# A decoder layer on eight cores: twelve of twenty query and gate slots split into three products, and the decay and rotation steps moved from GpSimd to VectorE

## The chip, the cores and the metric

One Trainium2 chip, all eight cores, one launch. Each core computes 64 of the 512 tokens of the output and reads all weights (about 200 MB). The metric is the device time in microseconds of the slowest core; a measurement is the median of several executions. The profile is of one further execution, read on its slowest core, core 7.

## The reference

One layer, depth 1, fp32, 512 tokens of width 2048. The part that matters:

```python
u = rms_norm(h, attn_norm[l])
gq, gk, gv, gg, ga, sq, sk, sv = split_cols(u @ w_in[l])      # 512, 512, 1024, 1024, 16, 1024, 128, 128 columns
o_gla = gla_group(gq, gk, gv, gg, ga, w_a_up[l], b_a_up[l], gla_norm[l])
o_swa = swa_sink_group(sq, sk, sv, sinks[l], positions)
h = h + jnp.concatenate([o_gla, o_swa], axis=-1) @ w_out[l]
h = h + conv_ffn(rms_norm(h, ffn_norm[l]), w_gate[l], w_up[l], conv_w[l], conv_b[l], w_down[l])
return rms_norm(h, final_norm)
```

In `gla_group` the decay is log_sigmoid(ga @ w_a_up + b_a_up) / 16, summed over chunks of 64 tokens; the keys are scaled by exp of the negative sum and the queries by exp of the sum; the output is normed and multiplied by silu(gg). `swa_sink_group` turns queries (16 heads of 64) and keys (2 heads) by rotary angles and attends over a window of 128 with a sink for each head. `conv_ffn` is silu(causal conv of width 3 over x @ w_gate) * (x @ w_up) @ w_down with 5632 inner columns.

## The kernel before, in words

**Work of a core.** A core has a window of 512 tokens that ends with its own 64. For keys, values and decay the whole window is worked on (`uT_hi`, `uT_lo`: 16 tiles of 128 x 512). For queries, output gates, the output projection and the feed-forward part only Q = 66 rows are (64 own and 2 before them for the convolution): `uf` ("query_rows"), 16 tiles of 128 x 66.

**Slots.** All weights are cut into 188 slots of 128 x (4 x 512) fp32, 1 MB each, worked through in a fixed order: 0 to 3 the keys of the linear attention (W_GK), 4 to 7 narrow ones (W_SM: window keys and values), 8 to 15 the window queries (W_SQ), 16 to 19 the queries of the linear attention (W_GQ), 20 to 27 the output gates (W_GG), 28 to 31 the tokens themselves (W_XT, "attended"), 32 to 39 the values (W_GV), 40 to 55 the output projection (W_WO), then eleven blocks of gate, up and down slots (W_FFN). `s = 4 * slot + tile` is the clock of the program: each engine walks s from 0 and does, at written-out values of s (the table of `S_...` constants), the small steps beside the products. An engine does its list strictly in order.

**Products.** A slot is either split or direct. Split: the fp32 weight `raw` is copied by ScalarE to `whi` (L714, `split_hi`), a rounded fp32r value, and VectorE writes the rest, `low` = raw - whi, over the raw data (L988, `split_lo`); both are done in pieces, of half a slot (128 x 1024) up to slot 47. TensorE then makes three fp32r products, hi*hi, lo*hi and hi*lo (`three`, L1327 to L1329). Direct (the set `DIRECT`: slots 8 to 27 and all gate slots): one fp32 matmul on the raw data (L1376, L1382, L1388 for slots 8 to 27, L1429 for gates), which the profile shows as two records. A direct slot needs nothing of ScalarE or VectorE.

**Where pieces go.** There are two `whi` buffers of two halves each up to slot 27, a third from slot 28. `PLACE` gives each piece the half that comes free first, `FREE_AFTER` the piece whose use frees it, and `SPLIT_AT` the s at which ScalarE and VectorE make the split: not more than 8 pieces ahead, and not before the half is free (`w_used`, counted up by TensorE after each piece).

**Loads.** SP issues all weight loads on one queue in the order of the slots, each into a place of a ring of raw buffers (7 `own` ones, and others that open when something else in the same memory is done: `early`, `between` after ke_ready, `sums` after the exponentials, `rope` after the rotated queries are ready, q_ready, and so on). Before a load it waits until TensorE has used what lay there (L566, L570). The load of slot 29 waits for slot 20's use, that of slot 34 (`rope`) for q_ready, that of slot 41 (`query`) for slot 27, and that of slot 44 (`scored`) for slot 31. A load that waits holds up all behind it.

**The steps beside the products, slots 8 to 27.** PE: `gla_z` at s = 36 and 42 (decay logits), queries turned at 67, `turn4` of the linear attention's queries at 83, `gla_scores` at 90 and 96. ACT: exp and log of softplus at s = 45 and 46, `keys_hi` 57, `decays` 70 (three exponentials), `queries_hi` 96, `swa_rows` 56 and 61, `gate_silu` 97. DVE: `z_part` at 36 and 42, `chunk_sums` (four scans, L1066) and `chunk_tails` (L1076) at 57, `gla_queries` 83, `scores_lo` 91 and 97. POOL has the rest, as a plain list with a wait before each step: rotation of the keys (L607 to L613), log decay t2 - t1 (L618), the keys' low part (L621), decays to the chunk's end (L625), keys times decay (L632), rotation of the queries (L641 to L644) and their low part (L649). After that POOL does `gla_rstd` (L653) and small steps of the later stages.

Of the kernel before, what the change touches and what calls it, by code (L numbers as in the profile page):

```python
# [18 lines left out]
F32 = mybir.dt.float32  # L19
# [69 lines left out]
DIRECT |= {*range(W_SQ, W_XT)}  # L89
# [96 lines left out]
S_SOFTPLUS, S_SUMS, S_DECAY, S_SQOUT, S_SQT = (45, 46), 57, 70, (56, 61), 67  # L186
S_KHI, S_QHI = 57, 96
# [7 lines left out]
def build(nc, xw, xt, xq_in, pos, wsm, ws, wa_in, wau_in, par_in, cst_in, sinks, final_norm, out):  # L195
# [3 lines left out]
    def place(name, shape, dt=F32, at=None):  # L199

        size = 4 * int(np.prod(shape[1:]))
        off = top[0] if at is None else at
        if at is None:
            top[0] += (size + 31) // 32 * 32
        return nc.alloc_sbuf_tensor_at(name, shape, dt, offset=off), off
# [47 lines left out]
    _, o_ub = place("query_rest", [P, KT, Q])  # L253
# [103 lines left out]
    def sem(name):  # L357
        return ctx.enter_context(nc.semaphore(name))
# [5 lines left out]
    uq_ready = sem("uq_ready")  # L364
# [98 lines left out]
    def unsplit(w, c):  # L463

        return raw[RING[LOAD_OF["w", w]]][:, NW * c:NW * c + NW]
# [110 lines left out]
    def _(pool):  # L576
# [27 lines left out]
        pool.wait_ge(trig_ready, 1)  # L604
        pool.wait_ge(small_free, 1)
        for a in range(0, P, 64):
            step(pool.tensor_tensor(rtmp[a:a + 32, 0:KEYS], kraw[a + 32:a + 64, :], sinT[a + 32:a + 64, :], ALU.mult))  # L607
            step(pool.tensor_tensor(rtmp[a + 32:a + 64, 0:KEYS], kraw[a:a + 32, :], sinT[a:a + 32, :], ALU.mult))
        step(pool.tensor_tensor(kraw[:, :], kraw[:, :], cosT[:, :], ALU.mult))
        step(pool.tensor_tensor(kraw[:, :], kraw[:, :], rtmp[:, 0:KEYS], ALU.add))  # L610
        for i in range(KVH):
            for a in range(0, P, HD):
                pool.tensor_copy(kdup[a:a + HD, i, :], kraw[HD * i:HD * i + HD, :]).then_inc(k_roped, 1)  # L613
                pool.wait_ge(k_roped, 2 * i + a // HD + 1)

        pool.wait_ge(z_ln, 1)
        pool.wait_ge(z_min, GH)
        pool.tensor_tensor(t2[:, :, :], t2[:, :, :], t1[:, :, :], ALU.subtract).then_inc(log_decay, 1)  # L618
        pool.wait_ge(log_decay, 1)
        pool.wait_ge(k_hi, 1)  # L620
        pool.tensor_tensor(klo[:, :, :], kdup[:, :, :], khi[:, :, :].bitcast(F32), ALU.subtract).then_inc(k_ready, 1)  # L621
        pool.wait_ge(k_ready, 1)
        pool.wait_ge(tails_ready, 1)
        for h in range(GH):
            pool.tensor_tensor(t2[:, h, :].rearrange("p (n c) -> p n c", c=CH),  # L625
                               E[:, h, :].rearrange("p (n o) -> p n o", o=1).broadcast_to([P, NCH, CH]),
                               t1[:, h, :].rearrange("p (n c) -> p n c", c=CH), ALU.subtract).then_inc(decay_ready, 1)
            pool.wait_ge(decay_ready, h + 1)

        pool.wait_ge(e_key, 1)  # L630
        pool.wait_ge(gk_free, GH)
        pool.tensor_tensor(k[:, :, :], k[:, :, :], t1[:, :, :], ALU.mult).then_inc(ke_ready, 1)  # L632
        pool.wait_ge(ke_ready, 1)

        pool.wait_ge(sqT_raw, 2)
        turned = rtmp[:, :].rearrange("p (f q) -> p f q", f=8)

        def over(t, a, n):
            return t[a:a + n, :].rearrange("p (o q) -> p o q", o=1).broadcast_to([n, 8, Q])
        for a in range(0, P, 64):  # L640
            step(pool.tensor_tensor(turned[a:a + 32], sqT[a + 32:a + 64, :, :], over(sinq, a + 32, 32), ALU.mult))  # L641
            step(pool.tensor_tensor(turned[a + 32:a + 64], sqT[a:a + 32, :, :], over(sinq, a, 32), ALU.mult))
        step(pool.tensor_tensor(sqT[:, :, :], sqT[:, :, :], over(cosq, 0, P), ALU.mult))
        pool.tensor_tensor(sqT[:, :, :], sqT[:, :, :], turned, ALU.add).then_inc(q_roped, 1)  # L644
        pool.wait_ge(q_roped, 1)
        for m in range(2):
            rows, other = slice(HD * m, HD * m + HD), slice(HD * (1 - m), HD * (2 - m))
            pool.wait_ge(q_hi, m + 1)
            pool.tensor_tensor(q2[other, m::2, :], sqT[rows, :, :], q2[rows, m::2, :].bitcast(F32), ALU.subtract).then_inc(q_ready, 1)  # L649
            pool.wait_ge(q_ready, m + 1)  # L650
# [52 lines left out]
    def _(act):  # L703
# [32 lines left out]

        def rotary_sines():
            act.wait_ge(sin_in, 1)
            act.activation(sinT[:, :], ang[:, :], ACT.Sin, scale=trig[:, 1:2]).then_inc(sin_out, 1)
            act.activation(cosT[:, :], ang[:, :], ACT.Sin, scale=0.5).then_inc(sin_out, 1)  # L740
# [27 lines left out]
        def decays():  # L768
            act.wait_ge(decay_ready, GH)
            act.activation(t1[:, :, :], t2[:, :, :], ACT.Exp, scale=1.0 / 16).then_inc(e_key, 1)  # L770
            act.activation(eq[:, :, 0:OWN], t2[:, :, O0:WT], ACT.Exp, scale=-1.0 / 16).then_inc(e_query, 1)
            act.activation(eq[:, :, OWN:Q], t2[:, :, H0:O0], ACT.Exp, scale=-1.0 / 16).then_inc(e_query, 1)
# [118 lines left out]
        for s in range(4 * NSLOT):  # L891
# [19 lines left out]
            if s == 4 * W_SM + 2:  # L911
                act.wait_ge(cst_loaded, 16)
                rotary_sines()
            if s == S_SV:
                window_values()
# [66 lines left out]
    def _(dve):  # L982
# [73 lines left out]

        def z_part(h):
            dve.wait_ge(z_abs, h + 1)
            dve.tensor_scalar(t2[:, h, :], ps[4 + h % 2][:, :], par[:, R_BA + h:R_BA + h + 1], 0.0, ALU.add, ALU.min).then_inc(z_min, 1)

        def chunk_sums():

            dve.wait_ge(log_decay, 1)
            dve.wait_ge(keep_ready, 1)
            for h in range(GH):
                ins = dve.tensor_tensor_scan(t1[:, h, :], keep[:, :], t2[:, h, :], 0.0, ALU.mult, ALU.add)  # L1066
            step(ins)
# [171 lines left out]
        for s in range(4 * NSLOT):  # L1239
# [12 lines left out]
            if s == 4 * W_SQ:  # L1252
                small_out()
# [70 lines left out]
    def _(pe):  # L1324
# [18 lines left out]
        def slot(w):  # L1343

            for c in range(QC):
# [24 lines left out]
                elif w < W_GQ:  # L1370
# [5 lines left out]
                    ins = pe.matmul(ps[7 - g][0:Q, :], uf[:, kt, :], unsplit(w, c), start=kt == 0, stop=kt == KT - 1, skip_group_check=True)  # L1376
                elif w < W_GG:
# [4 lines left out]
                    ins = pe.matmul(ps[0][0:Q, :], uf[:, kt, :], unsplit(w, c), start=kt == 0, stop=kt == KT - 1, skip_group_check=True)  # L1382
                elif w < W_XT:
# [4 lines left out]
                    ins = pe.matmul(ps[5 - g][0:Q, :], uf[:, kt, :], unsplit(w, c), start=kt == 0, stop=kt == KT - 1, skip_group_check=True)  # L1388
# [307 lines left out]
```

## Time and profile before

| what | value |
|---|---|
| time, median of 3 runs | 661.86 us (661.25 to 693.07) |
| the profiled execution, its own time | 657.89 us |
| its span on core 7, first to last instruction | 656.1 us |
| spans of the eight cores | 649.1 to 656.1 us |
| busy: PE, DVE, ACT, POOL | 94%, 59%, 52%, 16% |
| HBM read | 201.00 MB, 307 GB/s over the span |

How to read it: all stages' durations come from the one profiled execution, whose own time is 3.97 us under the median of the runs; 1.8 us of it lie outside the span. A matmul's busy time in the records (0.39 us) is longer than its distance to the next (0.23 us), since matmuls overlap; the distances are what adds up. "PEclk" and the number ahead of the DMA share in a window are the granted TensorE clock as a part of full speed.

### The profile page before, as it was taken

What the parts mean: (1) busy time and instruction counts of PE and PEld (TensorE: products, weight loads), DVE (VectorE), ACT (ScalarE), POOL (GpSimd) and SP (SyncE); (2) the same over time, 40 slices, a digit from 0 to 9 for tenths busy, and PEclk for the clock granted to TensorE, in tenths of its full rate; (3) what the DMA queues carried; (4) which work ended last, traced back from release to release, by engine and by line L of the source; (5) the groups of instructions that cost most, each with busy time, mean ns of one, the idle gap of its engine ahead of it and who ended that gap; (6) DMA issues with size and microseconds to landing.
All of it is one profiled execution on the core that took longest, in us unless ns stands there. A gap on an engine that the chain in (4) does not pass through costs nothing.

```text
span 656.1 us, 6556 instructions; the slowest of 8 cores (649.1 to 656.1 us)
## 1 busy us (share of the span) xinstructions
PE 613.9 (94%) x2488; PEld 378.2 (58%) x2488; DVE 385.4 (59%) x449; ACT 342.1 (52%) x399; POOL 102.1 (16%) x78
## 2 busy tenths in 40 slices
PE   2999999999999999999998989999999999898973
PEld 1788933345998565454655555647374746564562
DVE  1896424014687877736566655656565464664784
ACT  2851223334669594655555544635455554462674
POOL 1573034830001200200101010101000010101012
PEclk9799999999999999999999988888888888998986
DMA  8955589889979999999999999999999999999991
GB/s 196 334 217 192 191 258 341 301 253 340 351 243 320 332 318 308 340 344 343 344 338 325 349 343 344 341 323 342 346 346 345 335 335 341 344 351 337 324 301 38
DMA packets 28864, 201.96 MB, mean 308 GB/s; under 512 B 3294, under 2 KB 3550, under 8 KB 4894
## 3 DMA queue, kind: packets, MB, share of 16 engines
q1 hardware_dynamic: 28496, 200.07, 90.2%
q0 software_dynamic: 256, 1.20, 1.0%
q8 instruction: 20, 0.33, 0.2%
q10 hardware_dynamic: 80, 0.26, 0.2%
q14 instruction: 12, 0.10, 0.1%
HBM read 201.00 MB, written 0.52 MB: 307 GB/s over the span
## 4 chain that ended last, share of the span: by engine, by line
PE 72%; DMA 8%; DVE 7%; ACT 5%; issue 5%; POOL 1%; SPq 0%; POOLq 0%; ACTq 0%; DVEq 0%
PE ps L1429 24%; DMA raw_own<-ws 8%; PE ps L1447 7%; PE ps L1327 7%; PE ps L1328 7%; PE ps L1329 7%; PE ps L1439 5%; PE ps L1376 4%; PE ps L1388 4%; ACT whi_extra L714 2%; DVE conv L1219 2%; PE ps L1382 2%; ACT conv L870 2%; DVE low_own L988 1%; PE ps L1558 1%
## 5 line engine op out<-in xcount | busy, mean ns | idle before, releaser
L988 DVE TENSOR_TENSOR low_own<-raw_own,whi 128x2048 fp32r<-128x2048 f32 (+2 forms) x58 | 95.7, 1662 | 53.6 <-ACT whi L714 53.2
L714 ACT ACTIVATE whi<-raw_own 128x2048 fp32r<-128x2048 f32 (+2 forms) x58 | 79.0, 1377 | 40.6 <-PE ps L1329 21.4
L1429 PE MATMUL ps<-raw_own,query_rows 128*66 128x512 f32 x160 | 77.6, 634 | 0.0
L667 POOL TENSOR_TENSOR silu<-silu,rstd_bcast 128x256 f32<-128x256 f32 x11 | 23.0, 2091 | 337.3 <-ACT silu L877 337.3
L1429 PEld LDWEIGHTS ps<-raw_own,query_rows 128*66 128x66 f32 x160 | 23.2, 148 | 43.8 <-issue 42.7
L1327 PE MATMUL ps<-uT_hi,whi 128*128 128x512 f32 (+1 forms) x96 | 36.0, 375 | 13.1 <-DVE low_own L988 13.1
L1447 PE MATMUL ps<-whi,hiddenT 128*128 128x512 f32 x88 | 42.1, 479 | 1.3 <-DVE hiddenT L1236 1.3
L860 ACT ACTIVATE gate_rows<-ps 66x512 f32<-66x512 f32 x11 | 6.5, 593 | 61.9 <-PE ps L1429 61.9
L1209 DVE TENSOR_TENSOR gateT<-ps,rstd_bcast 128x256 f32<-128x256 f32 x11 | 4.7, 424 | 55.5 <-PE ps L1340 55.5
L1439 PE MATMUL ps<-whi,ub 128*128 128x512 f32 x88 | 37.1, 421 | 0.0
L1329 PE MATMUL ps<-uT_lo,whi 128*128 128x512 f32 (+1 forms) x96 | 35.3, 368 | 0.0
L1447 PE MATMUL ps<-low_own,hiddenT 128*128 128x512 f32 x80 | 33.7, 421 | 0.0
L1439 PE MATMUL ps<-low_own,ub 128*128 128x512 f32 x80 | 33.3, 416 | 0.0
L1439 PE MATMUL ps<-whi_last,ub 128*128 128x512 f32 x44 | 20.3, 461 | 10.6 <-DVE low_turned L988 2.7
L862 ACT ACTIVATE up_rows<-ps 128x512 f32<-128x512 f32 x11 | 6.6, 596 | 44.1 <-PE ps L1439 44.1
L1328 PE MATMUL ps<-uT_hi,low_own 128*128 128x512 f32 (+1 forms) x80 | 29.2, 365 | 0.0
L1327 PEld LDWEIGHTS ps<-uT_hi,whi 128*128 128x128 f32 x96 | 19.1, 199 | 17.5 <-DVE low_own L988 13.5
L996 DVE SCALAR_TENSOR_TENSOR uT_lo<-raw_own,params,uT_hi 128x512 fp32r<-128x512 f32 x16 | 19.1, 1221 | 13.6 <-ACT uT_hi L726 13.6
L988 DVE TENSOR_TENSOR low_mixed<-raw_mixed,whi 128x2048 fp32r<-128x2048 f32 x5 | 11.5, 2292 | 22.9 <-ACT whi L714 22.9
L1376 PE MATMUL ps<-raw_own,query_rows 128*66 128x512 f32 x56 | 24.8, 594 | 0.0
L1388 PE MATMUL ps<-raw_own,query_rows 128*66 128x512 f32 x56 | 24.7, 592 | 0.0
L1429 PE MATMUL ps<-raw_late,query_rows 128*66 128x512 f32 x48 | 23.1, 628 | 0.0
(369 smaller groups left out, 1462.5 us busy)
## 6 DMA issues: line engine op xcount, KB each, us to landing
raw_own<-ws SPq DMA_DIRECT2D x87, 1024.0 KB, 18.6
raw_late<-ws SPq DMA_DIRECT2D x18, 1024.0 KB, 26.3
raw_decay<-ws SPq DMA_DIRECT2D x10, 1024.0 KB, 20.9
raw_sums<-ws SPq DMA_DIRECT2D x10, 1024.0 KB, 23.6
raw_scored<-ws SPq DMA_DIRECT2D x10, 1024.0 KB, 24.8
raw_keys<-ws SPq DMA_DIRECT2D x9, 1024.0 KB, 25.6
raw_gated<-ws SPq DMA_DIRECT2D x9, 1024.0 KB, 25.2
raw_mixed<-ws SPq DMA_DIRECT2D x8, 1024.0 KB, 27.6
```

Of the source, the lines that this page charges most:

```text
L667: pool.tensor_tensor(sg[:, :, :], sg[:, :, :], rB2[:, 0:OWN].rearrange("p (o t) -> p o t", o=1) .broadcast_to([P, 4, OWN]), ALU.mult).then ...
L714: act.activation(piece(whi, p), piece(raw, p), ACT.Copy).then_inc(hi_done, 1)
L988: dve.tensor_tensor(piece(low, p), piece(raw, p), piece(whi, p).bitcast(F32), ALU.subtract).then_inc(lo_done, 1)
L996: dve.scalar_tensor_tensor(out=ulo[:, kt, :], in0=chunk[:, WT * c:WT * c + WT], scalar=par[:, R_ATTN + kt:R_ATTN + kt + 1], in1=uhi[:, kt, ...
L1327: pe.matmul(dst, a[0], b[0], start=first, stop=False, skip_group_check=True)
L1328: pe.matmul(dst, a[1], b[0], start=False, stop=False, skip_group_check=True)
L1329: return pe.matmul(dst, a[0], b[1], start=False, stop=last, skip_group_check=True)
L1376: ins = pe.matmul(ps[7 - g][0:Q, :], uf[:, kt, :], unsplit(w, c), start=kt == 0, stop=kt == KT - 1, skip_group_check=True)
L1388: ins = pe.matmul(ps[5 - g][0:Q, :], uf[:, kt, :], unsplit(w, c), start=kt == 0, stop=kt == KT - 1, skip_group_check=True)
L1429: ins = pe.matmul(ps[0][0:Q, :], uf[:, kt, :], unsplit(w, c), start=first, stop=last, skip_group_check=True)
L1439: ins = pe.matmul(ps[1][:, :], ub[:, kt, :], part, start=first and n == 0, stop=last and n == 1, skip_group_check=True)
L1447: ins = pe.matmul(ps[4 + j][:, :], hT[:, b % 2, c, :], part, start=b == 0 and c == 0 and n == 0, stop=b == FB - 1 and c == QC - 1 and n == ...
```

## The change

Twelve of the twenty direct slots 8 to 27 become split ones: 10, 12, 14, 16, 18, 20 and 22 to 27. The query rows get a high and a low part of their own (`uqh` by ScalarE at s = 26, `uql` by VectorE at s = 32), and the products go through `query_product`. All of POOL's steps listed above go to VectorE, at values of s of their own: key rotation 38, log decay 51, scans 53, tails and decays to the end 58 (the latter now one operation in place of four), keys' low part 59, keys times decay 68, query rotation 76, queries' low part 86. On ScalarE `decays` goes from s = 70 to 64 and `queries_hi` from 96 to 84. The order of the loads and their waits are as before.

```diff
 DIRECT = {W_FFN + 4 * _g + _j for _g, (_kind, _b) in enumerate(FFN) for _j in range(4) if _kind == "gate"}
-DIRECT |= {*range(W_SQ, W_XT)}
+
+QUERY_SPLIT = {*range(W_SQ + 2, W_GQ + 6, 2), *range(W_GQ + 6, W_XT)}
+DIRECT |= {*range(W_SQ, W_XT)} - QUERY_SPLIT
...
-S_SOFTPLUS, S_SUMS, S_DECAY, S_SQOUT, S_SQT = (45, 46), 57, 70, (56, 61), 67
-S_KHI, S_QHI = 57, 96
+S_SOFTPLUS, S_SUMS, S_DECAY, S_SQOUT, S_SQT = (45, 46), 53, 64, (56, 61), 67
+S_KROPE, S_LOGS, S_TAILS, S_KEYS, S_QROPE = 38, 51, 58, 68, 76
+S_KHI, S_QHI = 57, 84
...
-    _, o_ub = place("query_rest", [P, KT, Q])
+    uqh, o_ub = place("query_rows_hi", [P, KT, Q], F32R)
+    uql, _ = place("query_rows_lo", [P, KT, Q], F32R, at=o_post)
...
-        pool.wait_ge(trig_ready, 1)
-        pool.wait_ge(small_free, 1)
-        for a in range(0, P, 64):
-            step(pool.tensor_tensor(rtmp[a:a + 32, 0:KEYS], kraw[a + 32:a + 64, :], sinT[a + 32:a + 64, :], ALU.mult))
-            step(pool.tensor_tensor(rtmp[a + 32:a + 64, 0:KEYS], kraw[a:a + 32, :], sinT[a:a + 32, :], ALU.mult))
-        step(pool.tensor_tensor(kraw[:, :], kraw[:, :], cosT[:, :], ALU.mult))
-        step(pool.tensor_tensor(kraw[:, :], kraw[:, :], rtmp[:, 0:KEYS], ALU.add))
-        for i in range(KVH):
-            for a in range(0, P, HD):
-                pool.tensor_copy(kdup[a:a + HD, i, :], kraw[HD * i:HD * i + HD, :]).then_inc(k_roped, 1)
-                pool.wait_ge(k_roped, 2 * i + a // HD + 1)
...
-        pool.wait_ge(z_ln, 1)
-        pool.wait_ge(z_min, GH)
-        pool.tensor_tensor(t2[:, :, :], t2[:, :, :], t1[:, :, :], ALU.subtract).then_inc(log_decay, 1)
-        pool.wait_ge(log_decay, 1)
-        pool.wait_ge(k_hi, 1)
-        pool.tensor_tensor(klo[:, :, :], kdup[:, :, :], khi[:, :, :].bitcast(F32), ALU.subtract).then_inc(k_ready, 1)
-        pool.wait_ge(k_ready, 1)
...
-        pool.wait_ge(tails_ready, 1)
-        for h in range(GH):
-            pool.tensor_tensor(t2[:, h, :].rearrange("p (n c) -> p n c", c=CH),
-                               E[:, h, :].rearrange("p (n o) -> p n o", o=1).broadcast_to([P, NCH, CH]),
-                               t1[:, h, :].rearrange("p (n c) -> p n c", c=CH), ALU.subtract).then_inc(decay_ready, 1)
-            pool.wait_ge(decay_ready, h + 1)
-
-        pool.wait_ge(e_key, 1)
-        pool.wait_ge(gk_free, GH)
-        pool.tensor_tensor(k[:, :, :], k[:, :, :], t1[:, :, :], ALU.mult).then_inc(ke_ready, 1)
-        pool.wait_ge(ke_ready, 1)
...
-        pool.wait_ge(sqT_raw, 2)
-        turned = rtmp[:, :].rearrange("p (f q) -> p f q", f=8)
-
...
-        for a in range(0, P, 64):
-            step(pool.tensor_tensor(turned[a:a + 32], sqT[a + 32:a + 64, :, :], over(sinq, a + 32, 32), ALU.mult))
-            step(pool.tensor_tensor(turned[a + 32:a + 64], sqT[a:a + 32, :, :], over(sinq, a, 32), ALU.mult))
-        step(pool.tensor_tensor(sqT[:, :, :], sqT[:, :, :], over(cosq, 0, P), ALU.mult))
-        pool.tensor_tensor(sqT[:, :, :], sqT[:, :, :], turned, ALU.add).then_inc(q_roped, 1)
-        pool.wait_ge(q_roped, 1)
...
-            pool.wait_ge(q_hi, m + 1)
-            pool.tensor_tensor(q2[other, m::2, :], sqT[rows, :, :], q2[rows, m::2, :].bitcast(F32), ALU.subtract).then_inc(q_ready, 1)
...
+        def query_rows_hi():
+            act.wait_ge(uq_ready, 2)
+            act.activation(uqh[:, :, :], uf[:, :, :], ACT.Copy).then_inc(uq_hi, 1)
...
         def decays():
-            act.wait_ge(decay_ready, GH)
+            act.wait_ge(decay_ready, 1)
             act.activation(t1[:, :, :], t2[:, :, :], ACT.Exp, scale=1.0 / 16).then_inc(e_key, 1)
...
+            if s == 4 * W_SM + 10:
+                query_rows_hi()
...
+        def query_rows_lo():
+
+            dve.wait_ge(uq_hi, 1)
+            dve.tensor_tensor(uql[:, :, :], uf[:, :, :], uqh[:, :, :].bitcast(F32), ALU.subtract).then_inc(uq_lo, 1)
...
+        def keys_rope():
+            dve.wait_ge(trig_ready, 1)
+            dve.wait_ge(small_free, 1)
+            for a in range(0, P, 64):
+                dve.tensor_tensor(rtmp[a:a + 32, 0:KEYS], kraw[a + 32:a + 64, :], sinT[a + 32:a + 64, :], ALU.mult)
+                ins = dve.tensor_tensor(rtmp[a + 32:a + 64, 0:KEYS], kraw[a:a + 32, :], sinT[a:a + 32, :], ALU.mult)
+            step(ins)
+            step(dve.tensor_tensor(kraw[:, :], kraw[:, :], cosT[:, :], ALU.mult))
+            step(dve.tensor_tensor(kraw[:, :], kraw[:, :], rtmp[:, 0:KEYS], ALU.add))
+            for i in range(KVH):
+                for a in range(0, P, HD):
+                    dve.tensor_copy(kdup[a:a + HD, i, :], kraw[HD * i:HD * i + HD, :]).then_inc(k_roped, 1)
+
+        def keys_lo():
+            dve.wait_ge(k_hi, 1)
+            dve.tensor_tensor(klo[:, :, :], kdup[:, :, :], khi[:, :, :].bitcast(F32), ALU.subtract).then_inc(k_ready, 1)
+
+        def log_decays():
+            dve.wait_ge(z_ln, 1)
+            dve.wait_ge(z_min, GH)
+            dve.tensor_tensor(t2[:, :, :], t2[:, :, :], t1[:, :, :], ALU.subtract).then_inc(log_decay, 1)
+
+        def decays_to_end():
+            dve.wait_ge(tails_ready, 1)
+            dve.tensor_tensor(t2[:, :, :].rearrange("p h (n c) -> p (h n) c", c=CH),
+                              E[:, :, :].rearrange("p h (n o) -> p (h n) o", o=1).broadcast_to([P, GH * NCH, CH]),
+                              t1[:, :, :].rearrange("p h (n c) -> p (h n) c", c=CH), ALU.subtract).then_inc(decay_ready, 1)
+
+        def keys_decayed():
+            dve.wait_ge(e_key, 1)
+            dve.wait_ge(gk_free, GH)
+            dve.tensor_tensor(k[:, :, :], k[:, :, :], t1[:, :, :], ALU.mult).then_inc(ke_ready, 1)
+
+        def queries_rope():
+            dve.wait_ge(sqT_raw, 2)
+            turned = rtmp[:, :].rearrange("p (f q) -> p f q", f=8)
+
+            def over(t, a, n):
+                return t[a:a + n, :].rearrange("p (o q) -> p o q", o=1).broadcast_to([n, 8, Q])
+            for a in range(0, P, 64):
+                dve.tensor_tensor(turned[a:a + 32], sqT[a + 32:a + 64, :, :], over(sinq, a + 32, 32), ALU.mult)
+                ins = dve.tensor_tensor(turned[a + 32:a + 64], sqT[a:a + 32, :, :], over(sinq, a, 32), ALU.mult)
+            step(ins)
+            step(dve.tensor_tensor(sqT[:, :, :], sqT[:, :, :], over(cosq, 0, P), ALU.mult))
+            dve.tensor_tensor(sqT[:, :, :], sqT[:, :, :], turned, ALU.add).then_inc(q_roped, 1)
+
+        def queries_lo(m):
+            rows, other = slice(HD * m, HD * m + HD), slice(HD * (1 - m), HD * (2 - m))
+            dve.wait_ge(q_hi, m + 1)
+            dve.tensor_tensor(q2[other, m::2, :], sqT[rows, :, :], q2[rows, m::2, :].bitcast(F32), ALU.subtract).then_inc(q_ready, 1)
...
             if s == 4 * W_SQ:
+                query_rows_lo()
                 small_out()
             for g in range(2):
                 if s == S_MIXS[g] + 1:
@@ -1281,9 +1301,24 @@
             if s in S_Z:
                 for h in range(2):
                     z_part(2 * S_Z.index(s) + h)
+            if s == S_KROPE:
+                keys_rope()
+            if s == S_LOGS:
+                log_decays()
             if s == S_SUMS:
                 chunk_sums()
+            if s == S_TAILS:
                 chunk_tails()
+                decays_to_end()
+            if s == S_KHI + 2:
+                keys_lo()
+            if s == S_KEYS:
+                keys_decayed()
+            if s == S_QROPE:
+                queries_rope()
+            if s == S_QHI + 2:
+                queries_lo(0)
+                queries_lo(1)
...
+        def query_product(dst, w, c, kt):
+
+            if w in DIRECT:
+                return pe.matmul(dst, uf[:, kt, :], unsplit(w, c), start=kt == 0, stop=kt == KT - 1, skip_group_check=True)
+            if w == min(QUERY_SPLIT) and c == 0:
+                pe.wait_ge(uq_lo, 1)
+            return three(dst, (uqh[:, kt, :], uql[:, kt, :]), weight(w, c), kt == 0, kt == KT - 1)
...
-                    ins = pe.matmul(ps[7 - g][0:Q, :], uf[:, kt, :], unsplit(w, c), start=kt == 0, stop=kt == KT - 1, skip_group_check=True)
+                    ins = query_product(ps[7 - g][0:Q, :], w, c, kt)
...
-                    ins = pe.matmul(ps[0][0:Q, :], uf[:, kt, :], unsplit(w, c), start=kt == 0, stop=kt == KT - 1, skip_group_check=True)
+                    ins = query_product(ps[0][0:Q, :], w, c, kt)
...
-                    ins = pe.matmul(ps[5 - g][0:Q, :], uf[:, kt, :], unsplit(w, c), start=kt == 0, stop=kt == KT - 1, skip_group_check=True)
+                    ins = query_product(ps[5 - g][0:Q, :], w, c, kt)
```

## Rows read from the trace of the kernel before

**Rows 1.** The page: busy time, granted clock and DMA in 40 slices

```profile
PE 613.9 (94%) x2488; PEld 378.2 (58%) x2488; DVE 385.4 (59%) x449; ACT 342.1 (52%) x399; POOL 102.1 (16%) x78
...
PEclk9799999999999999999999988888888888998986
DMA  8955589889979999999999999999999999999991
```

**Rows 2.** The chain that ended last, its end: start us, us, what

```profile
604.10 37.36 DMA raw_own<-ws
...
641.48 1.07 ACT whi_last L714
```

**Rows 3.** Windows: stretch, us, busy by engine (PE, PEld, DVE, ACT, POOL), clock, DMA, GB/s

```profile
125.00:130.00 5.00, 5.00 (x13) 1.58 (x12) 0.00 (x0) 0.68 (x1) 4.76 (x4) 1.00 0.63 261
130.00:135.00 5.00, 5.00 (x17) 1.80 (x16) 0.43 (x1) 0.00 (x0) 3.95 (x4) 1.00 0.27 82
180.00:185.00 5.00, 5.00 (x44) 5.00 (x44) 3.25 (x5) 3.16 (x6) 0.00 (x0) 1.00 0.29 103
215.00:220.00 5.00, 4.65 (x27) 2.92 (x26) 4.40 (x7) 2.64 (x6) 2.95 (x1) 1.00 0.72 270
400.00:500.00 100.00, 97.25 (x309) 58.40 (x308) 55.53 (x56) 49.96 (x45) 6.59 (x3) 0.81 1.00 340
500.00:600.00 100.00, 95.54 (x309) 55.57 (x308) 60.30 (x59) 50.36 (x45) 6.58 (x3) 0.88 1.00 341
```

**Rows 4.** Timeline of SP, the loads' queue: start us, us, line, what

```profile
131.84 4.01 SPq L566 DMA_DIRECT2D raw_own<-xt  x2
...
145.27 0.33 SPq L570 DMA_DIRECT2D raw_rope<-ws  x1
...
159.60 0.33 SPq L570 DMA_DIRECT2D raw_query<-ws  x1
...
182.81 0.33 SPq L570 DMA_DIRECT2D raw_scored<-ws  x1
```

**Rows 5.** Windows: the stage of the query and output-gate slots

```profile
82.30:159.60 77.30, 77.30 (x217) 27.99 (x216) 18.48 (x29) 24.93 (x31) 31.49 (x25) 1.00 0.89 297
```

**Rows 6.** The chain that ended last, at slot 20

```profile
128.38 3.43 PE ps L1388 x8
```

**Rows 7.** Timeline of PE in the output projection: start us, us, what

```profile
222.77 0.39 PE L1328 MATMUL ps<-whi_extra,mixT 128*66 128x512 f32 x1
...
228.51 0.39 PE L1329 MATMUL ps<-low_scored,mixT 128*66 128x512 f32 x1
```

**Rows 8.** Groups by line and form: count, busy us, mean ns, idle before

```profile
L988 DVE TENSOR_TENSOR low_own<-raw_own,whi_extra 128x1024 fp32r<-128x1024 f32 x4 | 4.8, 1216 | 2.9 <-ACT whi_extra L714 2.9
...
L714 ACT ACTIVATE whi_extra<-raw_own 128x1024 fp32r<-128x1024 f32 x4 | 4.1, 1048 | 1.5 <-PE ps L1329 1.5
...
L988 DVE TENSOR_TENSOR low_own<-raw_own,whi 128x2048 fp32r<-128x2048 f32 x2 | 4.6, 2284 | 0.4 <-ACT whi L714 0.4
```

**Rows 9.** Timeline of POOL in the stage: start us, us, what

```profile
103.28 4.50 POOL L618 TENSOR_TENSOR t<-t,t 128x2048 f32<-128x2048 f32 x1 [13.20 <-ACT t L756]
...
121.89 4.50 POOL L632 TENSOR_TENSOR k<-k,t 128x2048 f32<-128x2048 f32 x1 [2.50 <-issue]
...
131.60 1.21 POOL L643 TENSOR_TENSOR sqT<-sqT,cosq 128x528 f32<-128x528 f32 x1
```

**Rows 10.** Timeline of DVE: the scans and the tails

```profile
107.82 5.60 DVE L1066 TENSOR_TENSOR_SCAN t<-keep,t 128x512 f32<-128x512 f32 x4 [10.33 <-POOL t L618]
...
113.66 1.17 DVE L1076 TENSOR_TENSOR chunk_tails<-chunk_tails,t 128x4 f32<-128x4 f32 x6
```

**Rows 11.** Timeline of ACT: the exponential of decays()

```profile
119.85 1.91 ACT L770 ACTIVATE t<-t 128x2048 f32<-128x2048 f32 x1
```

**Rows 12.** Cores: span and granted clock

```profile
core 3: 650.6 us, clock 0.978
core 4: 652.0 us, clock 0.926
```

More of the change, by code:

```diff
@@ L363, in build @@
     x_hi, x_lo, x_sq, sq_added = sem("x_hi"), sem("x_lo"), sem("x_sq"), sem("sq_added")
-    uq_ready = sem("uq_ready")
+    uq_ready, uq_hi, uq_lo = sem("uq_ready"), sem("uq_hi"), sem("uq_lo")
     par_loaded, cst_loaded, pos_loaded, sink_loaded, wau_loaded = (
@@ L630, in _ @@
-        pool.wait_ge(e_key, 1)
-        pool.wait_ge(gk_free, GH)
-        pool.tensor_tensor(k[:, :, :], k[:, :, :], t1[:, :, :], ALU.mult).then_inc(ke_ready, 1)
-        pool.wait_ge(ke_ready, 1)
-        pool.wait_ge(sqT_raw, 2)
-        turned = rtmp[:, :].rearrange("p (f q) -> p f q", f=8)
-        def over(t, a, n):
-            return t[a:a + n, :].rearrange("p (o q) -> p o q", o=1).broadcast_to([n, 8, Q])
-        for a in range(0, P, 64):
-            step(pool.tensor_tensor(turned[a:a + 32], sqT[a + 32:a + 64, :, :], over(sinq, a + 32, 32), ALU.mult))
-            step(pool.tensor_tensor(turned[a + 32:a + 64], sqT[a:a + 32, :, :], over(sinq, a, 32), ALU.mult))
@@ L643, in _ @@
-        step(pool.tensor_tensor(sqT[:, :, :], sqT[:, :, :], over(cosq, 0, P), ALU.mult))
-        pool.tensor_tensor(sqT[:, :, :], sqT[:, :, :], turned, ALU.add).then_inc(q_roped, 1)
-        pool.wait_ge(q_roped, 1)
-        for m in range(2):
-            rows, other = slice(HD * m, HD * m + HD), slice(HD * (1 - m), HD * (2 - m))
-            pool.wait_ge(q_hi, m + 1)
-            pool.tensor_tensor(q2[other, m::2, :], sqT[rows, :, :], q2[rows, m::2, :].bitcast(F32), ALU.subtract).then_inc(q_ready, 1)
-            pool.wait_ge(q_ready, m + 1)
```

## The prediction

> **What bounds the kernel now.** I read the page first. TensorE is busy in 94% of the span, in nearly every slice, and the granted clock is full until about 390 us; below it the DMA engines are at nine tenths from about 220 us to the end, with holes in the first third [rows 1]. Two candidates, so the end decides. The chain that ended last has, near its end, one load of a weight slot, issued at 604.10 us and landed 37.36 us later; the last split, the last products and the output follow from that landing [rows 2]. At about 340 GB/s, or 3.1 us a slot of 1.05 MB, 37.4 us are the twelve slots queued before it and itself. So TensorE had run up to the transfers, and the time is: when the transfers end, plus 14.6 us. From 400 to 600 us they run at a share of 1.00, also where the clock is 0.81 [rows 3]. Nothing there can be hastened; what can be taken out is idle DMA time ahead of it.
>
> The windows of 5 us show where that is: shares of 0.63 and 0.27 in 125 to 135 us, 0.29 in 180 to 185, and 0.72 in 215 to 220 [rows 3]. That is 1.9 + 3.7 + 3.6 + 1.4 = 10.6 us, and some 12 with the few hundredths that their neighbours lack. The queue of SP says why: the next issues come at 131.84 and 182.81 us, each right when TensorE finishes the slot whose buffer the load takes (slot 20, slot 31) [rows 4]. In the stage of 82.3 to 159.6 us TensorE has no idle time at all, while VectorE is busy for 18.5 us and GpSimd for 31.5 of 77.3 us [rows 5]. So now: TensorE bounds this stage, its progress frees buffers, and the freed buffers set when the transfer engines start.
>
> **The change, part by part, in the profiled execution.**
>
> *Products.* A direct slot is 4 tiles, each an fp32 matmul that shows as two records: 8 records take 3.43 us, as in slot 20 [rows 6]. Three split products with the same 66 stationary columns and 512 moving ones stand in the output projection: from 222.77 to 228.51 us there are 25 of them, 0.230 us each [rows 7]. A split slot is 12 x 0.230 = 2.76 us. Twelve slots save 12 x 0.67 = 8.1 us. The first half of them (10, 12, ... 20) gives 4.0 us by slot 20, the six in a row (22 to 27) the rest. The Trainium skill ("TensorE: Matmul & The Clock Gate", Back-to-back issue gap) has a sustained stream at 512 columns at about 131 ns a matmul; as an estimate from that page a slot would be 1.6 us and the saving some 22 us. The rows say 0.230 us, and I go by them.
>
> *Splits.* Each of the 12 slots is two pieces of 128x1024: ScalarE 1.05 us, then VectorE 1.22 us [rows 8]. A piece may start when the half buffer it takes is free. With the four half buffers dealt out, the piece for slot 10 follows slot 6, for 12 slot 7, for 14 slot 10, and so on; in the run of six each slot follows the one two before it. That is 24 pieces, about 22 of them inside the stage, 26.8 us of VectorE. The raw loads aren't missed: before, the load of slot 24 was there some 28 us ahead of use (twelve loads of 3.1 us between 82 and 116 us).
>
> *Query rows.* Two more operations of 16x66 columns, ScalarE 1.1 and VectorE 1.3 us by the rows for 1024 columns. They fall in the stage before (slots 6 and 7), where VectorE is idle, ahead of a wait for slot 7's end: cost nothing. If late, slot 10 waits, and it has 9 us of slack.
>
> *Moved steps.* VectorE needs 1.22 us for 1024 and 2.28 us for 2048 columns [rows 8], so about 0.16 us + 1.04 ns a column. Three steps of 2048 columns (log decay, decay to the end, keys times decay): 6.9 us, against 4.50 us each on GpSimd [rows 9]. Rotating the keys (6 of 256, 4 copies): 3.6. Keys' low part: 0.7. Rotating the queries (6 of 528): 4.3, against 1.2 us each [rows 9]. Queries' low part: 1.4. In all 16.9 us for GpSimd's 31.5. Nothing here was on TensorE's path, so the gain is only that results are earlier. With the old work VectorE has 18.5 + 26.8 + 16.9 = 62 us in a stage of some 71: 88% full, and in order. That is the price to check.
>
> *VectorE in order.* I walked through it. Exp and Ln end near 103.5 us, as now: GpSimd's log decay, which waits for them, starts at 103.28 [rows 9]. Then the low piece of slot 16 (to 105.7), log decay (108.0), second piece of 16 (109.2; TensorE wants it at 113), the four scans, 5.60 us (114.8), first piece of 18 (116.1), tails, 1.4 us (117.5) [rows 10], decays to the end (119.8), keys' low part (120.4), second piece of 18 at 121.7. TensorE reaches that piece at 120.1: **a stall of 1.6 us**. ScalarE now stands at s = 64 for decays(): its exponential, 1.91 us [rows 11], and two small ones end at 122.4, and only then come slot 20's high parts. VectorE: pieces of 20 to 126.3, keys times decay to 128.6 (GpSimd's ended at 126.4), pieces of 22 to 131.0, queries rotated by 135.2, a piece of 23 (136.4), gla_queries at 136.8. TensorE, at slot 22's third tile, wants these for the scores at 135.2: **a second stall of 1.6 us**. The queries' low part is ready by 139.5 instead of 145. In slots 24 to 27 I have each piece 0 to 0.6 us ahead of its use: none to spare.
>
> So TensorE ends slot 20 at 131.8 - 4.0 + 1.6 = 129.4 and slot 27 at 159.6 - 8.1 + 3.2 = **154.7 us, 4.9 us sooner**. With no stall it is 8.1; with two or three more in the tight run, 2.
>
> *SP's queue.* Every load there waits in order. The load after slot 20 goes out 2.4 us sooner. The hole of 125 to 135 us (5.5 us idle) keeps about 3. The loads of "rope" (queries ready, 145.27 before [rows 4]) and "between" (keys decayed) aren't held any longer by their steps. The load after slot 31 goes out 4.9 us sooner, at 177.9, and starts to move some 1.9 us later, as the one of 131.84 did (the hole's end was near 133.8); the transfers, 2.4 us ahead, are busy until 178.4. Of the hole of 180 to 185 (3.9 us with its edges) 1.4 stay. Transfers and TensorE are then both 4.9 us ahead. The hole at 215 to 220 stays, because both have moved alike. In that stage ScalarE, VectorE and GpSimd (gla_rstd) hold TensorE; they hang on slots and move with it.
>
> *Sum.* The last load lands 4.9 us sooner, and the tail of 14.6 us is unchanged. Profiled execution: 657.89 (its span of 656.1 and 1.8 us around it) - 4.9 = 653.0. The median of the runs shown stands 3.97 us above that execution; the forecast is 661.86 - 4.9 = **657.0 us**, 0.7% less. What a measurement of this kernel can tell from no change is about 2%, 13.2 us: the forecast is inside it, and even all the idle transfer time, 12 us, is.
>
> **The rivals.**
>
> A. *No stall, more holes closed.* If VectorE's short operations overlap better than my line has it, the full 8.1 us arrives: 661.9 - 8.1 = 653.8; with the hole at 215 us (1.4) and some of its neighbours too, 651. For: the stalls are 3.2 us out of a chain of 35. Against: all pieces late in the stage are just in time.
>
> B. *The gain is swallowed.* After 185 us some 144 slots are still to come, at 3.1 us each. If the transfers of eight cores, less held up, run 1.2% slower there, 5.4 us go: 657.0 + 5.4 = 662. The same comes out where TensorE, ahead by 4.9 us, is granted the 0.81 for longer and falls behind the transfers. For: 340 GB/s in 400 to 500 and 341 in 500 to 600 us [rows 3] look like a ceiling, perhaps a shared one. Against: they are as even as a ceiling that belongs to each core would be; and cores with clocks of 0.978 and 0.926 end 1.4 us apart [rows 12], so the clock hardly moves the end. The Trainium skill ("TensorE: Matmul & The Clock Gate", HAM oscillation — how this bites in real kernels) says that gaps between groups of products bring the lower clock on; here the idle of TensorE in 215 to 220 us passed at 1.00 [rows 3].
>
> C. *Slower: VectorE becomes the bound of the stage.* One mechanism: operations that read across partitions and broadcasts run on VectorE at GpSimd's price. Then the moved steps cost 31.5 rather than 16.9 us, 14.6 us more, nearly all on a chain without slack, and slot 27 ends at 154.7 + 14.6 - 4 (what the looser pieces take up) = 165 us, 6 us later than now; transfers, held through SP's waits, follow: 661.86 + 6 = 668. It decides at 8.1 us of stalls: above, the kernel is slower than before. For: 88% full even at my prices, in strict order. Against: the splits here, on all 128 partitions, take 1.04 ns a column, and GpSimd's 32x528 takes as long as its 128x528, so partitions count for little even there.
>
> D. *Moving from GpSimd does nothing, or hurts.* The Trainium skill ("Perfetto Trace Analysis", Optimizing Scalar/DVE Operations) warns that VectorE and GpSimd share a port to the memory, so shifting work between the two might not help. As a mechanism here: VectorE's 18.5 us don't get shorter, and results come no earlier, as I also find for keys times decay. That alone changes no term, since TensorE waited for none of them. It is in the forecast.
>
> **Chances.** Forecast (655 to 660 us) 0.45; A (below that to 651) 0.22; B 0.20; C 0.13. By the bound of 2%, 648.6 and 675.1: A's tail and an unforeseen gain leave 0.07 for faster; C's tail 0.06 for slower; 0.87 within. Range: 651 (A) to 665 (B whole, the near part of C).
>
> **What would show it.** Right: records of the split products 0.23 us apart in slots 10 to 27; TensorE's only idle in 82 to 155 us in waits of 1 to 3 us for VectorE, at slot 18's low piece and at the scores in slot 22; slot 27's end near 155; the hole at 130 us about 3 us wide, that at 180 under 2; the last load landing near 636.5 and still over 25 us after its issue. Wrong: many waits on low pieces between 140 and 155 us, VectorE's rotations above 1 us each, the hole at 130 us unchanged, or the last load landing as late as before although slot 27 ended 5 us sooner.

## The result, and the profile after

The changed kernel takes 656.76 us in the median (655.57 to 701.58, 4 runs), the kernel before 661.56 beside it. The ratio is 0.9906, with a 95% interval of 0.988 to 0.9933: 6.2 us less, between 4.4 and 7.9. It is within the 2% that count as no change, and clear of its own interval. Executions in which the cores of one die ran at a lower clock stand in the upper ends and are in no ratio.

The page of the changed kernel, whose profiled execution took 656.42 us, with core 5 the slowest:

```profile
span 654.3 us, 6719 instructions; the slowest of 8 cores (647.3 to 654.3 us)
...
PE 591.4 (90%) x2536; PEld 371.2 (57%) x2536; DVE 429.7 (66%) x496; ACT 369.0 (56%) x424; POOL 70.3 (11%) x53
...
PEclk9999999999999999999998989899989899989898
DMA  8965599899999999999999999999999999999961
```

Beside [rows 1]: VectorE has 44 us more, GpSimd 32 less, TensorE 22 less (the clocks of the two profiled cores differ too, 0.933 and 0.977), and in the row of the transfers the 7 of the twelfth slice, at about 190 us, has become a 9.

The windows of core 5 that answer to [rows 3] and [rows 5]:

```profile
125.00:130.00 5.00, 5.00 (x20) 2.10 (x19) 4.86 (x8) 1.14 (x2) 0.00 (x0) 1.00 0.79 287
130.00:135.00 5.00, 3.85 (x26) 2.82 (x25) 4.91 (x7) 3.12 (x6) 0.00 (x0) 1.00 0.82 252
...
180.00:185.00 5.00, 5.00 (x45) 5.00 (x43) 4.83 (x12) 2.42 (x3) 0.00 (x0) 1.00 0.95 308
...
400.00:500.00 100.00, 91.83 (x310) 50.61 (x308) 59.40 (x57) 51.11 (x46) 6.24 (x3) 0.97 1.00 339
500.00:600.00 100.00, 82.86 (x289) 48.45 (x290) 55.51 (x56) 48.35 (x44) 6.59 (x3) 0.97 0.99 336
```

```profile
79.60:150.50 70.90, 69.36 (x263) 33.85 (x262) 56.55 (x72) 45.00 (x51) 0.00 (x0) 1.00 0.94 309
```

The stage of slots 8 to 27 is shorter. The two windows of it don't start at the same point of the work (82.30 us is 0.1 us after slot 8's first product, 79.60 is 0.5 after it), so its length is taken from SP's queue below: 76.85 us before, 71.0 after, 5.8 less. Of the hole at 125 to 135 us 1.9 us are left, of the one at 180 to 185 nothing. VectorE is busy for 56.6 of 70.9 us.

The timeline of TensorE in that stage (start us, us, line, what, idle before it). It has waits in two places only:

```profile
116.74 0.39 PE L1364 MATMUL ps<-low_early,query_rows_hi 128*66 128x512 f32 x1
117.51 0.45 PE L1362 MATMUL ps<-whi,query_rows_hi 128*66 128x512 f32 x1 [0.38 <-DVE low_early L951]
...
130.67 0.40 PE L1364 MATMUL ps<-low_own,query_rows_hi 128*66 128x512 f32 x1
132.22 1.97 PE L1575 MATMUL ps<-gla_qe,k 128*128 128x66 f32 x16 [1.15 <-DVE gla_qe L1140]
...
142.04 0.39 PE L1362 MATMUL ps<-whi,query_rows_hi 128*66 128x512 f32 x1
...
144.56 0.40 PE L1364 MATMUL ps<-low_own,query_rows_hi 128*66 128x512 f32 x1
144.84 0.45 PE L1362 MATMUL ps<-whi,query_rows_hi 128*66 128x512 f32 x1
...
147.66 0.40 PE L1362 MATMUL ps<-whi,query_rows_hi 128*66 128x512 f32 x1
...
150.44 0.28 PE L1362 MATMUL ps<-gla_scores_hi,whi 128*128 128x264 f32 x1
```

From 142.04 to 144.56 us there are eleven distances of 0.229 us, the 0.230 of [rows 7]. From one slot to the next it is a little more: slots 25, 26 and 27 start at 142.04, 144.84 and 147.66 us and the last ends at 150.44, so a split slot takes 2.80 us and not 2.76. Reckoned from one start to the next, less those 0.23 us, the first wait costs 0.5 us (slot 18's second piece) and the second 1.3 (the scores in slot 22). The timeline of VectorE (the same columns) shows what is ahead of each:

```profile
106.26 4.56 DVE L1085 TENSOR_TENSOR_SCAN t<-keep,t 128x512 f32<-128x512 f32 x4
...
113.42 2.29 DVE L1053 TENSOR_TENSOR t<-chunk_tails,t 128x2048 f32<-128x2048 f32 x1
115.63 0.69 DVE L1044 TENSOR_TENSOR swa_k_lo<-kdup,swa_k_hi 128x512 fp32r<-128x512 f32 x1
116.23 1.22 DVE L951 TENSOR_TENSOR low_early<-raw_early,whi 128x1024 fp32r<-128x1024 f32 x1
...
121.69 2.29 DVE L1060 TENSOR_TENSOR k<-k,t 128x2048 f32<-128x2048 f32 x1
...
126.28 0.69 DVE L1069 TENSOR_TENSOR rtmp<-sqT,sinq 32x528 f32<-32x528 f32 x1
...
131.65 0.42 DVE L1140 SCALAR_TENSOR_TENSOR gla_qe<-ps,exp_q 128x264 f32<-128x264 f32 x1
```

The four scans take 4.56 us, not the 5.60 of [rows 10]: that is most of the difference between the 1.6 us of stall forecast at slot 18 and the 0.5 us seen. Before, one of the four took 2.23 us and the others 1.19 to 1.21, much the same on every core, and at that time GpSimd worked on the keys' low part (timeline of GpSimd, before):

```profile
107.86 2.25 POOL L621 TENSOR_TENSOR swa_k_lo<-kdup,swa_k_hi 128x512 fp32r<-128x512 f32 x1
```

In the changed kernel GpSimd does nothing in this stage. The third experiment comes back to this.

The end of the chain that ended last, beside [rows 2]:

```profile
604.71 34.87 DMA raw_own<-ws
...
639.60 1.07 ACT whi_last L671
```

It has the same form: a last load 35 us in the queue. It lands 1.9 us sooner than before, not the 4.9 of the forecast: in this execution the transfers ran at 336 to 339 GB/s where [rows 3] have 340 and 341. These two profiles come from different occasions, so the experiments repeat both kernels on one chip.

### The profile page after: what moved, and what is told of

It reads as the page before. It is cut to its first block, busy times and chain, and to the rows that moved or that the text cites. A ratio compares the mean times of both kernels' runs of the same rounds, so it can differ in the third digit from the quotient of the medians.

```text
span 654.3 us, 6719 instructions; the slowest of 8 cores (647.3 to 654.3 us)
## 1 busy us (share of the span) xinstructions
PE 591.4 (90%) x2536; PEld 371.2 (57%) x2536; DVE 429.7 (66%) x496; ACT 369.0 (56%) x424; POOL 70.3 (11%) x53
## 4 chain that ended last, share of the span: by engine, by line
PE 54%; DMA 29%; DVE 6%; ACT 4%; issue 3%; POOL 1%; SPq 1%; POOLq 0%; ACTq 0%; DVEq 0%
DMA raw_own<-ws 24%; PE ps L1472 14%; PE ps L1362 8%; PE ps L1364 7%; PE ps L1363 7%; DMA raw_late<-ws 5%; PE ps L1490 4%; PE ps L1482 4%; PE ps L1372 3%; DVE low_own L951 2%; PE ps L1409 1%; ACT whi_extra L671 1%; DVE conv L1238 1%; ACT whi L671 1%; POOL gla_rstd L610 1%
## 5 line engine op out<-in xcount | busy, mean ns | idle before, releaser
L951 DVE TENSOR_TENSOR low_own<-raw_own,whi 128x1024 fp32r<-128x1024 f32 (+2 forms) x76 | 117.0, 1555 | 83.3 <-ACT whi L671 83.0
L671 ACT ACTIVATE whi<-raw_own 128x1024 fp32r<-128x1024 f32 (+2 forms) x76 | 98.1, 1303 | 71.1 <-DMA raw_own<-ws 30.6
L1472 PE MATMUL ps<-raw_own,query_rows 128*66 128x512 f32 x160 | 75.0, 616 | 0.0
L1490 PE MATMUL ps<-whi,hiddenT 128*128 128x512 f32 x88 | 38.7, 440 | 4.3 <-DVE hiddenT L1255 4.3
L1490 PE MATMUL ps<-low_own,hiddenT 128*128 128x512 f32 x80 | 31.3, 391 | 0.0
L1490 PEld LDWEIGHTS ps<-whi,hiddenT 128*128 128x128 f32 x88 | 16.9, 192 | 12.0 <-DVE low_own L951 5.1
L610 POOL TENSOR_TENSOR gla_rstd<-gla_ms,mhalf 66x2 f32<-66x2 f32 x2 | 7.2, 3610 | 140.4 <-DVE gla_ms L1170 140.4
L1362 PE MATMUL ps<-whi,query_rows_hi 128*66 128x512 f32 x48 | 21.9, 457 | 0.4 <-DVE low_early L951 0.4
```

The costliest lines, as they stand in the source:

```text
L610: pool.tensor_tensor(g_rs[:, 2 * g:2 * g + 2], g_ms[:, 2 * g:2 * g + 2], mhalf[0:Q, 0:2], ALU.pow).then_inc(o_rstd, 1)
L671: act.activation(piece(whi, p), piece(raw, p), ACT.Copy).then_inc(hi_done, 1)
L951: dve.tensor_tensor(piece(low, p), piece(raw, p), piece(whi, p).bitcast(F32), ALU.subtract).then_inc(lo_done, 1)
L1362: pe.matmul(dst, a[0], b[0], start=first, stop=False, skip_group_check=True)
L1490: ins = pe.matmul(ps[4 + j][:, :], hT[:, b % 2, c, :], part, start=b == 0 and c == 0 and n == 0, stop=b == FB - 1 and c == QC - 1 and n == ...
```

## The experiments

Four kernels were run on one chip, with shared runs of the kernel before: 662.9 us in the median. The figure used for the stage is the time between two issues of SP, that of the four loads that wait for slot 7 (about 0.4 us after slot 8 starts) and that of slot 41's load, which waits for slot 27. In the first profiles it is 82.75 to 159.60, 76.85 us, before, and the same on every core; after, it is 79.62 to 150.63, 71.0 us, on core 5 and five others, and 72.6 on cores 0 and 2, where the granted clock was 0.83 from 130 to 140 us.

**1. The kernel before once more** (no edit).

> The kernel before once more, beside the others on one chip, for profiles of one occasion. Theory (the last load's landing sets the end, and the holes in the transfers ahead of 220 us set that landing): ratio 1.00; the query stage (slots 8 to 27) 77.3 us on every core. Rival (the transfer rate itself moves with occasion or kernel): the rate of 300 to 600 us, 341 GB/s in the first profile of before against 338 to 339 in that of the changed kernel, comes out near 338.5 here too if it is the occasion, and 341 if it is the kernel.

Ratio 1.000 (0.9984 to 1.0016). The rate from 300 to 600 us was 340 to 341 GB/s on the cores read. The stage took 80.0 to 80.9 us, not 77.3: in this run the granted clock fell inside it. In the windows of core 3, 10 us each, it was 0.90 from 100 to 110 us, 0.81 from 110 to 120 and 0.92 from 150 to 160, with TensorE busy all the while. The rival on the rate can't be judged by this run alone, but with the next.

**2. The changed kernel once more** (no edit).

> The changed kernel once more. Theory: 0.990 of before (6.5 us less), TensorE's stage 70.8 us, two waits in it (0.4 us at slot 18, 1.2 us or a little more at the scores of slot 22). Rival (gain partly swallowed by a lower rate): 0.995, and a rate between 300 and 600 us lower than that of the kernel before on the same chip by about 0.7%, or 3 us.

Ratio 0.9899 (0.988 to 0.9919), 6.7 us less. The stage took 71.3 to 72.3 us on the eight cores, 70.8 expected. The two waits that were expected are not there: on none of the eight cores does the trace show TensorE waiting in this stage. VectorE keeps its times (the four scans 4.57 us on core 3), but the granted clock was 0.85 and 0.86 from 100 to 120 us there, so TensorE came later to the same points. The stage is thus 8.5 us shorter than before on core 3 (79.95 to 71.41), where 5.8 were seen in the first profiles. And the rate:

```profile
300.00:600.00 300.00, 286.08 (x963) 164.84 (x962) 179.35 (x175) 157.29 (x140) 19.45 (x9) 0.92 1.00 341
```

This is core 3 of the changed kernel, at 341 GB/s. The kernel before has 340 on the same core and 341 on others. The lower rate of the first profile didn't come back with the changed kernel, so it belongs to that occasion, and the rival that the transfers give back the gain is out.

**3. Products only.** The split of the twelve slots, with every decay and rotation step on GpSimd as before. The places in the order are those of before too: the scans are at s = 57 and not 53, `decays` at 70 and not 64, `queries_hi` at 96 and not 84. So what this run lacks is the whole rearrangement, and not GpSimd's steps alone.

```diff
-DIRECT |= {*range(W_SQ, W_XT)}
+QUERY_SPLIT = {*range(W_SQ + 2, W_GQ + 6, 2), *range(W_GQ + 6, W_XT)}
+DIRECT |= {*range(W_SQ, W_XT)} - QUERY_SPLIT
...
+        def query_rows_hi():
...
+        def query_rows_lo():
...
-                    ins = pe.matmul(ps[7 - g][0:Q, :], uf[:, kt, :], unsplit(w, c), start=kt == 0, stop=kt == KT - 1, skip_group_check=True)
+                    ins = query_product(ps[7 - g][0:Q, :], w, c, kt)
```

> Only the split of the twelve slots; decay and rotation steps stay on GpSimd at their old places in the order. Theory (the moves buy nothing by themselves but are needed once the stage is shorter): TensorE comes to the scores in slot 22 at about 130.5 us on a core that starts the stage at 79.6, but the queries' exponential hangs on GpSimd's decays, which end no sooner than now (39.5 us into the stage, ke_ready at 44 us, qe_ready near 50); VectorE has 17 us less work, so its pieces come in time. Stage 71 to 73 us, ratio 0.990 to 0.994. The rotated queries are late (63 us into the stage as now), which holds the load of slot 34 and all behind it: a hole of up to 4 us more in the transfers near 140 us. Rival (what the prediction said of the moves: they change no term): the same as the changed kernel, 0.990, or better by the 1.6 us of stalls.

Ratio 0.9953 (0.9934 to 0.9972): 3.1 us less, not half of what the whole change gives. The ratio's interval does not meet that of the changed kernel. The stage took 75.9 to 78.4 us, more than both expectations: the theory had the direction right and the price too small. The timeline of GpSimd on core 3 says why:

```profile
114.45 7.84 POOL L627 TENSOR_TENSOR t<-chunk_tails,t 128x512 f32<-128x512 f32 x4 [7.13 <-DVE chunk_tails L1088]
124.37 4.57 POOL L634 TENSOR_TENSOR k<-k,t 128x2048 f32<-128x2048 f32 x1 [2.08 <-issue]
129.02 2.07 POOL L643 TENSOR_TENSOR rtmp<-sqT,sinq 32x528 f32<-32x528 f32 x1
...
137.65 2.09 POOL L645 TENSOR_TENSOR sqT<-sqT,cosq 128x528 f32<-128x528 f32 x1
...
142.81 3.51 POOL L651 TENSOR_TENSOR swa_q<-sqT,swa_q 64x528 fp32r<-64x528 f32 x2 [0.82 <-ACT swa_q L772]
```

An operation of 528 columns takes 2.07 to 2.17 us; in [rows 9] it is 1.21. The four of decays to the end take 7.84 us, 4.40 before. VectorE suffers as well (timeline, core 3):

```profile
108.33 4.56 DVE L1078 TENSOR_TENSOR_SCAN t<-keep,t 128x512 f32<-128x512 f32 x4
...
117.35 4.04 DVE L996 TENSOR_TENSOR low_own<-raw_own,whi 128x1024 fp32r<-128x1024 f32 x2
125.62 8.71 DVE L996 TENSOR_TENSOR low_own<-raw_own,whi 128x1024 fp32r<-128x1024 f32 x3 [4.23 <-ACT whi L716]
134.26 0.42 DVE L1133 SCALAR_TENSOR_TENSOR gla_qe<-ps,exp_q 128x264 f32<-128x264 f32 x1
134.60 4.05 DVE L996 TENSOR_TENSOR low_own<-raw_own,whi 128x1024 fp32r<-128x1024 f32 x2
...
148.07 2.36 DVE L996 TENSOR_TENSOR low_own<-raw_own,whi 128x1024 fp32r<-128x1024 f32 x2 [0.51 <-ACT whi L716]
```

Beside a working GpSimd a piece takes 2.0 to 2.9 us in the mean of these rows; as soon as GpSimd is done (146.3 us) two take 2.36 again. Three pieces that begin beside the 4.57 us operation take 8.71 us, where three alone take 3.7 (3 x 1.22). And the four scans, which meet no GpSimd operation here (it is idle from 107.3 to 114.45 us), take the 4.56 us of the changed kernel, though GpSimd has all its steps in this run. The two engines get in each other's way. The Trainium skill ("SBUF — State Buffer", Who interferes with whom) has the two engines share one pair of ports under an exclusive lock, and a VectorE operation with two SBUF inputs contends for it with a GpSimd operation that reads SBUF. The trace agrees: the 4.57 us operation of GpSimd, under way first, is hardly slowed (4.50 in [rows 9]), while of the 5.0 us that the three pieces lose 3.3 lie before its end at 128.94; and gla_qe, with one input in PSUM, keeps its 0.42 us.

What it does to TensorE and to the loads (TensorE's timeline and SP's, core 3):

```profile
127.17 0.46 PE L1361 MATMUL ps<-consts,gq_rows 66*128 66x66 f32 x4 [0.49 <-ACT gq_rows L831]
134.83 1.97 PE L1553 MATMUL ps<-gla_qe,k 128*128 128x66 f32 x16 [1.68 <-DVE gla_qe L1133]
149.35 0.45 PE L1340 MATMUL ps<-whi,query_rows_hi 128*66 128x512 f32 x1 [1.82 <-DVE low_own L996]
```

These three waits are 4.0 us, and the stage is 4.0 us shorter than before (79.95 to 75.95): together about the 8 us that the products save.

```profile
137.53 3.10 SPq L572 DMA_DIRECT2D raw_own<-ws  x2
146.35 0.33 SPq L572 DMA_DIRECT2D raw_rope<-ws  x1
```

The load of slot 34 goes out at 146.35 us, when GpSimd's last step (142.81 + 3.51) is done; in the changed kernel it goes at 137.96 on the same core, right behind its predecessor. As expected here, that makes a hole in the transfers, at 145 to 150 us.

**4. Moves only.** All twenty slots direct, the steps on VectorE as in the change.

```diff
-QUERY_SPLIT = {*range(W_SQ + 2, W_GQ + 6, 2), *range(W_GQ + 6, W_XT)}
+QUERY_SPLIT = set()
...
-            if w == min(QUERY_SPLIT) and c == 0:
+            if w == min(QUERY_SPLIT, default=-1) and c == 0:
```

> All twenty slots direct as before; decay and rotation steps on VectorE as in the change. Theory: TensorE waited for none of these steps, so the stage stays at 77.3 us and the time at 1.000 (within 0.2%). Rival (the earlier steps let loads out sooner): 0.995 or less. Rival (they cost): over 1.003.

Ratio 1.0009 (0.9992 to 1.0027): nothing. The stage took 77.5 to 80.7 us, 80.0 to 80.9 in the kernel before beside it, with the same holes near 130 and 180 us. Where it is shortest, on cores 0 and 1, the clock didn't fall as it did before: on core 0 it was 1.00 from 100 to 120 us. The first theory holds; both rivals are outside the interval.

**The holes add up to the times.** Idle time of the transfer engines is (1 - share) x length, a share above 1.00 counted as 1.00. Core 3 first. Windows of the kernel before, the changed one and products only, in this order:

```profile
120.00:125.00 5.00, 5.00 (x13) 1.66 (x12) 0.00 (x0) 0.00 (x0) 4.84 (x3) 1.00 0.71 229
125.00:130.00 5.00, 5.00 (x16) 1.77 (x15) 0.04 (x1) 0.68 (x1) 4.69 (x5) 1.00 0.00 0
130.00:135.00 5.00, 5.00 (x13) 1.60 (x12) 0.39 (x1) 0.00 (x0) 1.11 (x1) 1.00 0.75 233
...
175.00:180.00 5.00, 5.00 (x44) 5.00 (x43) 3.32 (x5) 2.92 (x6) 0.00 (x0) 1.00 0.54 154
180.00:185.00 5.00, 5.00 (x45) 5.00 (x44) 3.26 (x5) 3.16 (x7) 0.00 (x0) 1.00 0.57 198
```

```profile
125.00:130.00 5.00, 5.00 (x20) 2.17 (x18) 4.86 (x7) 2.12 (x2) 0.00 (x0) 1.00 0.48 157
130.00:135.00 5.00, 5.00 (x31) 3.70 (x30) 4.91 (x7) 3.23 (x6) 0.00 (x0) 1.00 0.62 224
...
175.00:180.00 5.00, 5.00 (x45) 5.00 (x44) 5.00 (x8) 4.76 (x8) 0.00 (x0) 1.00 1.02 356
```

```profile
125.00:130.00 5.00, 4.51 (x18) 1.83 (x17) 4.38 (x2) 4.01 (x5) 4.92 (x2) 1.00 0.38 116
130.00:135.00 5.00, 3.32 (x14) 1.50 (x12) 5.00 (x5) 1.06 (x1) 4.84 (x3) 1.00 0.58 215
...
145.00:150.00 5.00, 3.18 (x15) 1.68 (x13) 3.50 (x6) 4.04 (x7) 1.32 (x1) 1.00 0.37 136
```

From 120 to 150 and 175 to 185 us, the windows between these included, the kernel before is idle for 13.2 us, products only for 9.5, the changed kernel for 5.4. Differences to before: 3.7 and 7.8 us; the ratios give 3.1 and 6.7. One core alone can mislead: on core 7 the same windows give 0.6 and 5.5. The means of the eight cores are 12.3 us before, 9.1 products only, 6.0 changed and 11.9 moves only. So 3.2, 6.3 and 0.4 us of idle time are gone, and the ratios give 3.1 and 6.7 us less and 0.6 more (with an interval that holds none). TensorE's stage on core 3 is shorter by more, 8.5 and 4.0 us; where the rest goes was not traced.

## Why the prediction was right, and where it was not

- *What bounds the kernel:* right. On the chip the time follows the idle time of the transfers before 185 us, and that follows TensorE's stage.
- *Products, 0.230 us each:* right, 0.229 measured. But a slot takes 2.80 us and not twelve times that, 2.76, so the twelve save 7.6 us (12 x 0.63) and not 8.1. Less 1.8 us of stalls that is 5.8, and 5.8 us is what the stage is shorter by, at full clock.
- *The two stalls:* both in the places named, slot 18's second piece and the scores of slot 22, each waiting for VectorE. Their size was too large: 3.2 us forecast, 1.8 measured. The step that was mis-sized is "the four scans, 5.60 us": they take 4.56 once GpSimd doesn't work beside them, which is 1.0 of the 1.4 us. So the stage gained 5.8 us, not 4.9. In the second run of this kernel, at a lower clock, there were no waits at all.
- *None in slots 24 to 27:* right, there was no wait there.
- *The holes:* the one near 130 us was forecast at about 3 us and had 1.9; of the one at 180 us 1.4 were forecast to stay and none did. Both follow from the smaller stalls.
- *The last load:* forecast at 636.5 us, seen at 639.6 on the profiled core. Absolute times of two profiles from different occasions (336 to 339 against 340 to 341 GB/s) don't compare to 3 us.
- *The time:* 657.0 us forecast and 656.76 measured. By the ratios the gain is 6.2 and 6.7 us (intervals 4.4 to 7.9 and 5.4 to 8.0), not 4.9; that the median agrees to 0.3 us is luck. The profiled execution was forecast at 653.0 us and took 656.42, with the slower transfers of that occasion.
- **The step that failed** is "Nothing here was on TensorE's path, so the gain is only that results are earlier", with rival D's "that alone changes no term". Alone the moves change nothing (1.0009). But without them the products give 3.1 us and with them 6.7: the moves are worth 3.6 us, with the new places in the order that belong to them. GpSimd's steps and VectorE's new splits were each priced as if the other stood still, from a trace in which they hardly met. Rival D took the sharing of the two engines as a reason why moving might not help; here it is a reason why it does. How much of the 3.6 us is the slowing of the two engines and how much the earlier places of `decays` and `queries_hi`, no run separates.
- *Rival B* (the transfers or the clock give it back): the rate doesn't change; the clock's mean from 300 to 600 us was 0.91 and 0.92 in the experiments (core 3). *Rival C* (GpSimd's price on VectorE) is out: 0.70 us for 528 columns. *Rival A*, fewer stalls and holes, came true in part.

What stays open: that the transfers bound the end was read from chains, rates and holes, and no run took transfers or products out of the last stages to show it. Putting the query rotation behind gla_qe, which should take the 1.3 us wait away, splitting all twenty slots, and the steps on GpSimd with the new places in the order were not tried. Why the clock fell inside the stage in the experiments and, in the first profiles, only on two cores of the changed kernel isn't settled.

## What to carry to other kernels

Where engines meet that did not meet before, a price from the old trace is a price for the old neighbours: look which of them read SBUF at the same time after the change. Two edits of which one does nothing alone can still be one edit. In a kernel that ends on its transfers, add up their idle time and ask which wait makes each hole: only that comes back as time.

## What the runs showed of the hardware that was not expected

- Two-input operations in SBUF of VectorE and GpSimd that run beside each other slow each other down: on VectorE (128x1024) 1.22 to between 2.0 and 2.9 us, on GpSimd (528 columns) 1.21 to 2.09 us. The operation that is under way can stay as it is: 4.57 us beside waiting pieces, 4.50 without them. A scan of 512 columns is slowed too: 1.19 to 1.21 us, and 2.23 for the one of four that met GpSimd's operation.
- The granted clock can fall to 0.81 for 10 us in a stage in which TensorE is never idle: 80.0 to 80.9 us in the experiments for the stage that took 76.85 at full clock.
